# Up projection of a one-core encoder layer: U3 leaves its PSUM bank by a ScalarE copy instead of VectorE's difference

### What does this kernel compute?

```python
def conv_glu(x, w_up, conv_w, conv_b, w_down):
    u = x @ w_up                                   
    gate, val = jnp.split(u, 2, axis=-1)
    a = jax.nn.gelu(dwconv_centred(gate, conv_w, conv_b), approximate=False)
    return (a * val) @ w_down
```

### What does the change do?

U3 gets a copy of its own, on ACT. `u3_copy(step)` copies bank 1 after product 4 into `gate`, a tile that is free at that time, and PE's product 6 waits for the copy. `c22` subtracts `gate` from `p5c`, and waits for the copy where it waited for product 4. `gate_low`, which writes `gate` next, waits for `c22` in place of `conv_done`; the wait for `conv_done` is now the copy's. ACT does the copy at `i` = 0 of the next step, ahead of that step's first `operand_hi`, and once more after the loop. The semaphore `free_o` of the mLSTM becomes `bank_read` and serves both stages. The matmuls and their order stay.

```diff
+            def u3_copy(step):
+
+                act.wait_ge(s["op_used"], N_W + 7 * step + 5)
+                act.wait_ge(s["conv_done"], step)
+                nc.scalar.activation(gate[:, :], ps[:, 3 * (step % 2) + 1, :], ACT.Copy).then_inc(s["bank_read"], 1)
+
             def gate_low(step):
 
                 act.wait_ge(s["op_used"], N_W + 7 * step + 7)
-                act.wait_ge(s["conv_done"], step)
+                act.wait_ge(s["c22_done"], W_STEPS + step + 1)
...
                     elif i == 5:
                         u2_copy(step)
+                    if i == 0 and step:
+                        u3_copy(step - 1)
                     if i == 2 and step:
                         gate_low(step - 1)
...
+            u3_copy(FB - 1)
             operand_hi(N_UP)
...
             def c22(step):
                 dve.wait_ge(s["p5_copied"], W_STEPS + step + 1)
-                dve.wait_ge(s["op_used"], N_W + 7 * step + 5)
-                nc.vector.tensor_tensor(p5c, p5c, ps[:, 3 * (step % 2) + 1, :], ALU.subtract).then_inc(s["c22_done"], 1)
+                dve.wait_ge(s["bank_read"], ML_H + 1 + step + 1)
+                nc.vector.tensor_tensor(p5c, p5c, gate[:, :], ALU.subtract).then_inc(s["c22_done"], 1)
...
                     elif i == 6:
-                        pe.wait_ge(s["c22_done"], W_STEPS + step + 1)
+                        pe.wait_ge(s["bank_read"], ML_H + 1 + step + 1)
```

More of the change, by code:

```diff
@@ L359, in build @@
         w_hi_ready, w_lo_ready, unit_used = sem("w_hi_ready"), sem("w_lo_ready"), sem("unit_used")
-        names = """cols_done cols_ps const_in conv_a conv_b conv_sg mark e_done em_row exp_fx free_o free_v gate_rows
+        names = """cols_done cols_ps const_in conv_a conv_b conv_sg mark e_done em_row exp_fx bank_read free_v gate_rows
             gb_bc gb_in op_hi op_lo op_used t_formed seed_done p5_copied u2_copied c11_done c21_done
@@ L375, in build @@
         STARTS_AT_ONE = """w_done qk_done ylo_done vtr_done y_mul pv_done na_vt_ps mix_done qkt_done pv_free
-            free_v free_o na_qk_done yna_l merge_sg""".split()
+            free_v bank_read na_qk_done yna_l merge_sg""".split()
         class Chain:
@@ L789, in ml_projections @@
                             act.wait_ge(s["y_mul"], h * 2 + 1)
-                            nc.scalar.activation(ot[:, :, :], ps[:, 2:4, :], ACT.Sigmoid).then_inc(s["free_o"], 1)
+                            nc.scalar.activation(ot[:, :, :], ps[:, 2:4, :], ACT.Sigmoid).then_inc(s["bank_read"], 1)
                     do(hooks, u)
@@ L2074, in ml_projections @@
                 ub = h * 32 + U_ML
-                for c, (free, n) in enumerate((("free_v", 1), ("free_o", 1), ("conv_b", 2), ("conv_b", 4))):
+                for c, (free, n) in enumerate((("free_v", 1), ("bank_read", 1), ("conv_b", 2), ("conv_b", 4))):
                     pe.wait_ge(s[free], h * (1 if c < 2 else 4) + n)
@@ L2209, in _ @@
             na_v(0, {u: f for u, f in last_head.items() if u < 8})
-            pe.wait_ge(s["free_o"], ML_H + 1)
+            pe.wait_ge(s["bank_read"], ML_H + 1)
             na_qk(0, 0, {u - 8: f for u, f in last_head.items() if u >= 8})
```

### What did one profiled run look like?

How to read it: one execution, slowest core, us unless ns; L and a number is a source line. 1 busy time by engine, 2 the same in 40 slices (tenths; PEclk the granted TensorE clock), 3 DMA queues, 4 the chain that set the end, 5 groups by cost and what they waited for, 6 DMA issues and landing times.

```text
span 2806.1 us, 37346 instructions
## 1 busy us (share of the span) xinstructions
PE 2719.0 (97%) x13555; PEld 2287.4 (82%) x13555; DVE 1915.5 (68%) x2538; ACT 1269.5 (45%) x1747; POOL 227.8 (8%) x298
## 2 busy tenths in 40 slices
PE   8999999999999999999978999999999999999995
PEld 7788888888888888888867888888888888888884
DVE  4565454555443333336898998998999887778788
ACT  4444444443333222223455555555555554444444
POOL 2000001110100000001010111111111101000000
PEclk9999999999999999999988999999999999999998
DMA  4333333332334444448535677767777768457452
GB/s 154 94 90 84 89 90 95 80 87 74 90 87 121 123 139 134 123 123 327 192 118 133 186 174 207 189 178 196 197 193 176 195 180 326 146 206 262 158 183 87
DMA packets 473729, 427.06 MB, mean 152 GB/s; under 512 B 16008, under 2 KB 417724, under 8 KB 469376
## 3 DMA queue, kind: packets, MB, share of 16 engines
q1 hardware_dynamic: 400672, 302.03, 35.3%
q0 software_dynamic: 70144, 119.04, 16.3%
q10 hardware_dynamic: 2784, 4.26, 0.4%
HBM read 361.28 MB, written 64.01 MB: 152 GB/s over the span
## 4 chain that ended last, share of the span: by engine, by line
PE 75%; DVE 15%; issue 5%; ACT 4%; DMA 1%; ACTq 0%; DVEq 0%
PE ps L1993 14%; PE ps L1995 14%; PE ps L1994 14%; PE ps L2306 9%; PE ps L2255 6%; PE ps L2256 6%; PE ps L2257 6%; PE ps L2305 4%; ACT uw L994 2%; DVE uw L1564 2%; DVE quad L1546 1%; PE ps L1987 1%; DVE ah L1784 1%; PE ps L2203 1%; DVE p5u L1732 1%
## 5 line engine op out<-in xcount | busy, mean ns | idle before, releaser
L2306 PE MATMUL ps<-aop,uw 128*128 128x512 f32 x2408 | 846.6, 399 | 0.0
L1196 DVE TENSOR_TENSOR wlo<-raw,whi 128x512 fp32r<-128x512 f32 x416 | 286.8, 692 | 628.9 <-ACT whi L729 626.1
L2305 PE MATMUL ps<-aop,uw 128*128 128x256 f32 x2322 | 655.4, 282 | 24.1 <-DVE p5u L1732 17.4
L729 ACT ACTIVATE whi<-raw 128x512 fp32r<-128x512 f32 x416 | 260.7, 630 | 729.2 <-PE ps L1995 728.6
L1993 PE MATMUL ps<-xt_hi,whi 128*128 128x512 f32 x1408 | 553.8, 393 | 1.7 <-DVE wlo L1196 1.7
L1995 PE MATMUL ps<-xt_hi,wlo 128*128 128x512 f32 x1408 | 549.8, 390 | 0.0
L1994 PE MATMUL ps<-xt_lo,whi 128*128 128x512 f32 x1408 | 549.5, 390 | 0.0
L2306 PEld LDWEIGHTS ps<-aop,uw 128*128 128x128 f32 x2408 | 449.1, 189 | 102.2
L2305 PEld LDWEIGHTS ps<-aop,uw 128*128 128x128 f32 x2322 | 440.4, 190 | 35.5 <-issue 23.3
L1564 DVE TENSOR_TENSOR uw<-quad,uw 128x1024 fp32r<-128x1024 f32 x301 | 367.8, 1222 | 87.6 <-ACT uw L994 87.5
L994 ACT ACTIVATE uw<-quad 128x1024 fp32r<-128x1024 f32 x301 | 316.1, 1057 | 244.4 <-DVE quad L1546 126.1
(11 more groups left out here) (289 smaller groups left out, 3376.0 us busy)
## 6 DMA issues: line engine op xcount, KB each, us to landing
raw<-in_w_in SPq DMA_DIRECT2D x352, 256.0 KB, 2.8
quad<-in_ffn_w_up SPq DMA_DIRECT2D x172, 512.0 KB, 3.9
region<-in_ffn_w_down SPq DMA_DIRECT2D x32, 1280.0 KB, 9.2
a_dram<-ah SPq DMA_DIRECT2D x20, 1792.0 KB, 9.8
aopb<-a_dram POOLq DMA_DIRECT2D x28, 1280.0 KB, 8.0
quad<-in_ffn_w_up POOLq DMA_DIRECT2D x43, 512.0 KB, 7.0
w_region<-in_w_out SPq DMA_DIRECT2D x16, 1024.0 KB, 7.6
m_dram<-mh POOLq DMA_DIRECT2D x8, 1792.0 KB, 6.8
```

What stands on the lines that cost most here:

```text
L729: nc.scalar.activation(whi[:, k % HL, :], raw[:, k % RAW, :], ACT.Copy).then_inc(w_hi_ready, 1)
L1196: nc.vector.tensor_tensor(wlo[:, k % HL, :], raw[:, k % RAW, :], whi[:, k % HL, :].bitcast(F32), ALU.subtract).then_inc(w_lo_ready, 1)
L2305: mm(ps[:, bank, 0:256], uw[:, n % 3, 1, k, :], high, start=False, stop=False, skip_group_check=True)
L2306: last = mm(ps[:, bank, :], uw[:, n % 3, 0, k, :], both, start=first, stop=k == 7, skip_group_check=True)
```

### What were the times without the change?

| | us |
|---|---|
| runs shown | 2811.48, 2811.26, 2805.73 |
| median | 2811.26 |
| the profiled execution, its own time | 2807.85 |
| its span in the profile | 2806.1 |

### What was expected?

PE was busy 97%, but DVE with ACT was taken to set the up projection's pace. Gains of 5.4 + 0.87 = 6.3 us, taken as 6.2, against the three-run median 2811.26 gave 2805.0 us; range 2799 to 2811.

### Faster or slower?

New time over old: 0.9986, so close to no change.

Median 2804.38 us (20 runs, 2801.46 to 2808.80) against 2807.90 for the kernel before (20 runs beside it, 2805.51 to 2811.48): ratio 0.9986, 95% interval 0.9980 to 0.9992. The profiled execution took 2804.97 us (span 2803.3, 2.8 less than before).

The account below looks back on a forecast made before the run.

Parts of the forecast that it names:

- The stage's bound: Up projection: DVE and ACT by themselves need 40.47 us a pair of steps, PE needs 39.48.
- Point 1: Product 6, first stall: PE waits for operand_lo, later than the copy, and starts at 1727.14; 0.93 us won once.
- Point 2: From the second stall on, PE gains 0.30 us a pair and stands some 1.0 at op_lo of products 5 and 6.
- In all some 15 us: Expected sign in the new profile: total of PE's waits for DVE's operand_lo in odd steps.
- Point 3, sum of the stage: Up projection: 5.4 us by the 17th stall plus 0.87 in steps 37 to 41, 6.3, taken as 6.2.
- The term for the pairs: Up projection: DVE's loop gets 0.30 us shorter per pair, 16 x 0.30 in the sum.
- Point 3, last sentence: Down projection: it starts by events of the same engines, all as much earlier, so the 6.2 us is kept.
- Point 4: 43 added ACT copies of 0.58 us, 25 us in all, fit ACT's idle time; cost nothing, without cover 0.1 to 0.3 a pair.
- Point 6: gate_low's wait for c22 before overwriting gate costs nothing, since c22 ends a whole product ahead of product 6's end.
- Point 5: DVE's difference reads gate in SBUF instead of PSUM; cost 0.003 us each, nothing.
- The slower rival: Chance 0.05: the difference with two SBUF inputs is held while POOL issues a transfer; 18 us lost, 2823 us.
- Point 3, "a restart of PE costs some hundredths": Up projection: allowance of some hundredths for a PE restart, with which 6.3 us was taken as 6.2.

Follow-up runs that it names:

- e2: Changed kernel with both residual-path instructions on DVE cut to one column: 2792.60 us, ratio 0.9942 to the kernel before.
- e4: Kernel before, no copy; in odd steps DVE does the difference c22 ahead of product 6's operand: 2793.94 us, ratio 0.9946 to the kernel before.
- e6: Changed kernel with SP's second w_down load held back until four operands later: 2800.46 us, ratio 0.9976 to the kernel before.
- e9: Changed kernel with the held-back w_down load, timed once more: 2801.10 us, ratio 0.9972 to the kernel before.
- e5: Changed kernel timed again, nothing altered: 2803.07 us, ratio 0.9985 to the kernel before.
- e8: Kernel before with SP's second w_down load held back, no copy: 2806.57 us, ratio 0.9995 to the kernel before.
- e1: Changed kernel, copy kept, but PE's product 6 waits for the difference c22 again: 2808.89 us, ratio 1.0001 to the kernel before.
- e3: Kernel before with both residual-path instructions on DVE cut to one column: 2797.28 us, ratio 0.9956 to the kernel before.

### Why was the prediction right or wrong?

- *The stage's bound (DVE with ACT, 40.47 us a pair)*: right. 40.49 measured, and e2 to e4 move it by moving DVE's work alone. The stretch of DVE's timeline on which it rested takes 4.51 us after the change in the place where it took 4.81.
- *Point 1 (PE waits for `operand_lo`, 0.93 us won once)*: right in kind, a little less in size. From the mark of step 3 to that of step 4 it took 20.67 us before, 20.06 after and 19.84 in e6: 0.6 and 0.8 us won. PE follows DVE by 0.13 us there, where the forecast had 0.23.
- *Point 2 (some 1.0 us a pair at `op_lo` instead)*: right in kind. The marks give 40.49 - 39.48 = 1.0 us a pair, spread over products 4, 5 and 6; the profile lists 0.4 of it, at product 6. "In all some 15 us" of waits was wrong for that reason: 8.0 are listed.
- *Point 3, sum of the stage (6.2 us)*: 4.5 to 5.0 in this execution, 6.0 in e6 and e9, counted from the mark of step 1. The term for the pairs held; 1.2 of what is missing went in step 6, where DVE waited for `hx`. That wait came again in e5 (1.3 us) and e4 (2.0), less in e6 (0.5), and in step 6 of no other run. It goes with the length of the transfer: 7.4 to 7.8 us in the three that waited long, 6.2 in e6, 4.8 to 5.8 in all others, with the copy or without. DVE comes to it 1.5 us earlier, which leaves a long transfer less room, but with 7.8 us the kernel before would have waited too, about 1 us (POOL issued at 1610.2, DVE came at 1616.93; an estimate from these rows). Why the transfer is longer in some executions no run shows. Near 2180 us e4, e5 and e9 waited for the same kind of transfer again, by 1.6, 1.3 and 1.1 us. The forecast gave no term to a transfer on which DVE depends.
- *Point 3, last sentence ("all as much earlier, so it is kept")*: **the step that failed.** The stage behind starts by the same engines, but its first wait ends by a transfer, in a stretch where the DMA engines are full. 5.88 us at the last mark became 2.87 behind `left_tiles`: 1.4 in the transfer, 1.6 in the clock after the longer idle time. e6, e8 and e9 bear it out: with the load held back the copy is worth 5.5 us. That the awaited transfer got 1.4 us longer is read from the rows; which of the other transfers made it so is shown only as far as holding back one load shortens it.
- *Point 4 (the copy costs nothing)*: right within what e1 can tell, 0.7 us by the marks at most. *Point 6*: right, no wait for `c22` at `gate_low`.
- *Point 5 (the difference from SBUF costs the same)*: right. 0.69 us on the row after, 0.68 before. By an estimate from the table of the Trainium skill ("VectorE: DVE Perf Modes", the section on the TRN2 errata) it would have become 0.065 us shorter; the measurement decides, and it did not. The slower rival did not come either: with two SBUF inputs the difference (1726.27) still takes 0.69 us beside POOL's issue (1726.65, 0.57 us). By the Trainium skill ("SBUF — State Buffer", "Who interferes with whom") such a difference contends with a GpSimd instruction that reads SBUF; whether POOL's issue is one, no run here shows.
- *Point 3, "a restart of PE costs some hundredths"*: no row stood behind it. In step 21 after the change the first pair of matmuls after a late start takes 0.1 us more than the others.
- *The number*: against the kernel before beside it, 2807.90 - 6.2 = 2801.7 would have been the forecast, and 2804.38 was measured, 2.7 above. The stated 2805.0 came near it only because the three runs shown had a median 3.4 us above that of twenty, which is luck. The size was 0.22% forecast, 0.14% measured.

### What carries over to other kernels?

A wait on PE is worth what is behind it: before pricing its removal, find whose loop sets the period, by comparing a stretch of the pacing engine's own timeline with and without the wait; here 0.30 us of 1.29. If that engine has gaps in which it waits for a partner, try to move the late instruction into one: here that (e4) gave 14.5 us, a copy on an engine with time to spare 3.5. And do not take it that a gain in one stage is kept in the next: look at the DMA share behind the change and at which transfer the first wait there is for, and try to let the load that is needed last start last. Look also, inside the stage, for transfers that the engine which sets the pace only just finds landed.

### What did the runs show of the hardware?

TensorE's granted clock fell from 1.00 towards 0.50 (1.2 GHz in place of 2.4) behind an idle time of 2.43 us (changed kernel), 2.7 (e5), 1.9 (e2) and 2.9 (e3) at the same place. It stayed at 1.00 behind 2.35 us (e4), 1.05 (before), 1.2 (e1) and 0.88 (e6). The stretch from the first `racc` wait to the second tells the price: 17.08 to 17.13 us in the six kernels with such a wait and no fall, 18.68 to 18.72 in the changed kernel, e2 and e3, 20.01 in e5. So an idle time of about 2 us cost 1.6 us more here, that of e5 2.9, and it did not always: e2 paid after a shorter one than e4 did not pay for. What decides between them these runs do not show.
